# Expert results added by an accumulating scatter, with five weight slots, in a two-block transformer kernel

## The chip, the cores and the metric

The kernel runs on one core of a Trainium2 chip. The metric is the device time of one execution in microseconds. Three runs of the kernel before give a median of 3400.33 us (3399.72 to 3408.68).

## The reference

The input is 512 tokens of 1024 features, all in float32. A first block (sparse, sliding-window and forgetting attention, then a gated MLP with a convolution) is not touched by the change. A second block has two layers, and each ends in a mixture of experts. Per token a router picks 8 of 64 experts; an expert is a gated product of width 256. In short:

```python
for e, toks, ws in blocks:                      # tokens sorted by expert, in groups
    xb = x[toks]
    hb = silu(xb @ w_gate[e]) * (xb @ w_up[e])
    yb = (hb @ w_down[e]) * ws[:, None]
routed = segment_sum(yb, toks)                  # 8 results are added per token
shared = (silu(x @ ws_gate) * (x @ ws_up)) @ ws_down
x = layer_norm(ALPHA * x + gate2 * (routed + shared))
```

## The kernel before, in words

Each of the two layers goes through stages, each of them one block of instructions on every engine: token mixing (attention among it, `self_attention` through `attention`), `route_tokens`, `routed_experts` and `combine`.

**Routing.** `route_tokens` computes the router, a plan of passes on the chip itself, and the shared expert's hidden rows. A pass has 128 seats, one per partition. Passes come in rounds `r`: pass (r, 0) serves one expert with all 128 seats ("whole"), pass (r, 1) serves two experts with 64 seats each ("first" and "second"). The number of rounds is read from the plan at run time. Seats that hold no token carry an index past the end of the table.

**The rounds.** `routed_experts` runs the rounds in a loop on each engine; `both(r)` is the order written out by hand:

- POOL gathers each pass's token rows from a DRAM table `tokens` (`Passes.gather`, L2019) and scatters its results (L2857). Both are indirect DMAs of up to 128 rows of 4 KB; seats without a token are skipped by the bounds check. The scatter writes each result to a row of its own in the DRAM tensor `results`, which has 8 rows per token.
- PE turns the gathered rows (L2901), multiplies by gate and up (`up`, L2915), turns the hidden rows (L2926), multiplies by down (`down`, L2939) and finds the tokens of a later pass (L1997, L2000). In round r its order is up of (r, 0), down of (r-1, 1), turn, up of (r, 1), down of (r, 0), turn.
- ACT and DVE copy turned rows, form the hidden rows and weigh the results (L3007, L3085). DVE also computes the row numbers (`write_at`, L3079) in `weigh`.
- SP loads the weights: 2 MB for gate and up (`load_up`, L1953) and 1 MB for down (`load_down`, L1956) per expert, so 9 MB a round. There are three slots (`Experts.mem`), one each for whole, first and second. A load is issued as soon as PE has used the slot for the last time (L2803, `all_waited`). The first four loads are issued in `route_tokens` (`first_loads`), the next only when PE has used slot "whole" once.

PE waits for weights and results by semaphores; the POOL queue keeps the order gather (r+1, 0), scatter (r-1, 1), gather (r+1, 1), scatter (r, 0).

**The summing.** `combine` handles four tiles of 128 tokens. SP loads each tile's 8 rows a token in two halves of 2 MB (L3160). DVE adds four rows to one in `pair` (L3272, two rows to two; L3275, two to one). PE forms the shared expert's product (L3182, `shared`), adds the two row sums to it while turning them (L3189, `add`), turns the tile back to rows (L3197, `forward`) for the norm and, in the first layer, back to columns once more (L3210, `back`). DVE updates the residual (L3282), and takes the statistics. In the last layer POOL and DVE finish the rows and SP stores them.

Of the kernel before, what the change touches and what calls it, by code (L numbers as in the profile page):

```python
# [14 lines left out]
F32 = mybir.dt.float32  # L15
# [28 lines left out]
LISTS = (P, (TT + 1) * P, 1, 8, 64, 1, TT, TT)  # L44
# [12 lines left out]
def shape_constants():  # L57
# [44 lines left out]
    turns = TOP * token - T * TOP - TOP * np.arange(T // P, dtype=np.float32)[None, :]  # L102
    lists = np.concatenate([before, count, index, limits, steps, -1 - index, token - T, turns],
# [1819 lines left out]
class Experts:  # L1923
# [14 lines left out]
    def up(self, slot):  # L1938
        return self.mem[:, slot, 0:4 * DK * P].rearrange("p (h k n) -> p h k n", h=2, k=DK)

    def down(self, slot):
        return self.mem[:, slot, 4 * DK * P:6 * DK * P].rearrange("p (k n) -> p k n", k=2)

    def first_loads(self, sp, plan):


        es = [sp.value_load(plan[0:1, at:at + 1], min_val=0, max_val=EXPERTS - 1) for at in (0, P, P + 1)]
        for slot in range(3):
            self.load_up(sp, slot, es[slot])
        self.load_down(sp, self.WHOLE, es[0])  # L1950

    def load_up(self, sp, slot, e):
        sp.dma_start(self.mem[:, slot, 0:4 * DK * P], self.routed[e, :, 0:4 * DK * P]).then_inc(self.up_loaded[slot], 16)  # L1953

    def load_down(self, sp, slot, e):
        sp.dma_start(self.mem[:, slot, 4 * DK * P:6 * DK * P],  # L1956
                     self.routed[e, :, 4 * DK * P:6 * DK * P]).then_inc(self.down_loaded[slot], 16)
# [416 lines left out]
def route_tokens(prog, experts, passes, late_norms, mod, xT, rw, rb, shared_down, shared_down_loaded,  # L2374
# [9 lines left out]
    with ExitStack() as ctx:  # L2384
        hT = prog.sb(ctx, "hT_e", [P, DK, T])
        shared_up = prog.sb(ctx, "shared_up", [P, 2, DK, FF])
        rows_hat = prog.sb(ctx, "rows_hat", [P, TT, D])
# [26 lines left out]
        turn = prog.sb(ctx, "turn", [P, TT, EXPERTS])  # L2414
# [9 lines left out]
        with prog.stage("shared_loaded", "folded", "rows_turned", "stats_ready", "moments_ready", "root_ready", "rstd_ready",  # L2424
# [159 lines left out]
            def _(dve):  # L2584
# [9 lines left out]
                def shared_hidden(m):  # L2594
# [8 lines left out]
                                index.to_broadcast([P, 2])).then_inc(s["early"], 1)  # L2603
                dve.tensor_copy(info[:, :, :, 0], prog.absent.unsqueeze(2).to_broadcast([P, TT, EXPERTS])).then_inc(s["early"], 1)
# [126 lines left out]
                for i, (own, other) in enumerate((((1, 0), (0, 0)), ((0, 1), (1, 1)))):  # L2731
# [17 lines left out]
                passes.select(prog, dve, 0, one_of, [base[:, 0, 0:1]], seat, info)  # L2749
                link(dve.tensor_tensor_scan(turn[:, :, :].rearrange("p t e -> p (t e)"), prog.ones[:, 0:1].to_broadcast([P, TT * EXPERTS]),  # L2750
                                            sel[:, :, :].rearrange("p t e -> p (t e)"), 0.0, ALU.mult, ALU.add))
                tensors(turn[:, :, :], turn[:, :, :], sel[:, :, :], ALU.subtract)
                tensors(info[:, :, :, 1], turn[:, :, :], prog.turns.unsqueeze(2).to_broadcast([P, TT, EXPERTS]), ALU.add)
                dve.sem_inc(s["matched"], 1)
# [10 lines left out]
def routed_experts(prog, experts, passes, seat, info, plan, base):  # L2765
# [4 lines left out]
    with ExitStack() as ctx:  # L2770
        note, x, gathered, halves = passes.note, passes.x, passes.gathered, passes.halves
        share = prog.sb(ctx, "share", [P, P])
        write_at = ctx.enter_context(nc.sbuf_tensor(f"write_at_{prog.stages}", [P, 2], mybir.dt.uint32))
# [10 lines left out]
        with prog.stage("matched", "found", "noted", "read_noted", "turned", "copied_dve", "copied_act",  # L2784
                        "up_made_0", "up_made_1", "up_made_2", "silu_ready", "hid_ready", "hid_turned", "hid_copied",
                        "down_made_0", "down_made_1", "down_made_2", "write_noted", "y_dve", "y_act", "go", "shared_out", drains=False) as (block, s):
# [3 lines left out]
            whole, first, second = experts.WHOLE, experts.FIRST, experts.SECOND  # L2790

# [18 lines left out]
            @block.sync  # L2810
            def _(sp):
                def load_up(r, b):
                    es = experts_of(sp, r, b)
                    if past(r, 1):
                        all_waited(sp, up_made[b], r)
                    for i, e in enumerate(es):
                        experts.load_up(sp, b + i, e)

                def load_down(r, b):
                    es = experts_of(sp, r, b)  # L2820
                    if past(r, 1):
                        all_waited(sp, down_made[b], 2 * r)
                    for i, e in enumerate(es):
                        experts.load_down(sp, b + i, e)

                end = end_of(sp)
                load_up(1, 0)
                load_down(0, 1)
                load_up(1, 1)
                load_down(1, 0)  # L2830
                last = end + 1
                with sp.Fori(2, last) as r:
                    load_up(r, 0)
                    load_down(r - 1, 1)
                    load_up(r, 1)
                    load_down(r, 0)
                load_up(last, 0)
                load_down(end, 1)
                load_down(last, 0)

            @block.gpsimd
            def _(pool):
# [8 lines left out]
                def scatter(r, b):  # L2851
                    j = 2 * r + b
                    pool.wait_ge(s["write_noted"], j + 1)
# [3 lines left out]
                    pool.indirect_dma_start(d["results"],  # L2857
                                            bass.IndirectOffsetOnAxis(ap=write_at[:, b:b + 1], axis=0), y[:, b, :],
                                            None, bounds_check=last_row, oob_is_err=False).then_inc(scattered[b], 16)
# [3 lines left out]
                last_token, last_row = pool.to_reg(T - 1), pool.to_reg(TOP * T - 1)  # L2863
# [21 lines left out]
            def _(pe):  # L2885
# [19 lines left out]
                def up(r, b):  # L2905
# [7 lines left out]
                    for k in range(DK):  # L2913
                        for i, part in enumerate((ALL,) if b == 0 else halves):
                            made = pe.matmul(up_ps[part, b, :].rearrange("p (h n) -> p h n", h=2), xT[:, b, k, part],  # L2915
                                             experts.up(b + i)[:, :, k, :], start=(k == 0), stop=(k == DK - 1))
# [12 lines left out]
                def down(r, b):  # L2929
# [4 lines left out]
                    for side in range(2):  # L2934
                        if past(j, 1):
                            pe.wait_ge(s["y_dve"] if side == 0 else s["y_act"], j)
                        for k in range(2):
                            for i, part in enumerate((ALL,) if b == 0 else halves):
                                made = pe.matmul(y_ps[part, side, :], hidT[:, b, k * P + part.start:k * P + part.stop],  # L2939
                                                 experts.down(b + i)[:, k, side * 512:(side + 1) * 512],  # L2940
# [98 lines left out]
            def _(dve):  # L3039
# [34 lines left out]
                def weigh(r, b):  # L3074
                    j = 2 * r + b
                    dve.wait_ge(s["noted"], j + 1)
                    if past(j, 2):
                        dve.wait_ge(scattered[b], 16 * r)
                    dve.tensor_scalar(write_at[:, b:b + 1], note[:, bass.ds(j, 1), 0], float(T * TOP), None,  # L3079
                                      ALU.add).then_inc(s["write_noted"], 1)  # L3080
# [43 lines left out]
def combine(prog, passes, shared_down, hid, shared_loaded, xT, factor, gain, shift, rows_of_norm, out):  # L3124
# [7 lines left out]
    results = d["results"].rearrange("(t p r) n -> t p r n", p=P, r=TOP)  # L3132
    half_r = TOP // 2
    with ExitStack() as ctx:
        rows_sb = prog.sb(ctx, "rows_sb", [P, 2 * TT, half_r, D])
# [9 lines left out]
        with prog.stage(*[f"loaded_{j}" for j in range(2 * TT)], "halved", "paired", "turned", "updated", "rows_made",  # L3145
# [11 lines left out]
            def _(sp):  # L3157
                for j in range(2 * TT):
                    t, part = j // 2, j % 2
                    sp.dma_start(rows_sb[:, j, :, :],  # L3160
                                 results[t, :, part * half_r:(part + 1) * half_r, :]).then_inc(s[f"loaded_{j}"], 16)
                    if out is not None and j == 1:
# [13 lines left out]
            def _(pe):  # L3176
# [8 lines left out]
                def add(t, part):  # L3185
                    j = 2 * t + part
                    pe.wait_ge(s["paired"], j + 1)
                    for m in range(DK):
                        pe.matmul(sums(t, m), rows_sb[:, j, 0, m * P:(m + 1) * P], prog.ident[:, :], start=False,  # L3189
# [79 lines left out]
            def _(dve):  # L3269
                def pair(j):  # L3270
                    dve.wait_ge(s[f"loaded_{j}"], 16)
                    dve.tensor_tensor(rows_sb[:, j, 0:2, :], rows_sb[:, j, 0:2, :], rows_sb[:, j, 2:4, :],  # L3272
                                      ALU.add).then_inc(s["halved"], 1)
                    dve.wait_ge(s["halved"], j + 1)
                    dve.tensor_tensor(rows_sb[:, j, 0, :], rows_sb[:, j, 0, :], rows_sb[:, j, 1, :],  # L3275
                                      ALU.add).then_inc(s["paired"], 1)
# [25 lines left out]
                pair(1)  # L3302
                for t in range(1, TT):
                    pair(2 * t)
                    update(t - 1)
                    pair(2 * t + 1)
# [15 lines left out]
def second_block(prog, xT, all_mod, late, out):  # L3322
    nc, d = prog.nc, prog.dram
    with ExitStack() as ctx:
# [3 lines left out]
        prog.before, prog.count, prog.index, prog.limits, prog.steps, prog.behind, prog.absent, prog.turns = [  # L3328
# [5 lines left out]
        for l in range(LAYERS):  # L3334
# [4 lines left out]
            with ExitStack() as mixer:  # L3339
# [4 lines left out]
                with ExitStack() as heads:  # L3344
# [13 lines left out]
                                   [(w_sT[:, :, :], d["gating_weights"][l]), (b_wide[:, :, :], d["gating_shifts"][l])])  # L3358
# [5 lines left out]
            with ExitStack() as summed, ExitStack() as moe:  # L3364
# [15 lines left out]
                combine(prog, passes, shared_down, hid, shared_loaded, xT, mod[:, GATE2:GATE2 + DK], norms[:, 2, :],  # L3380
# [6 lines left out]
def build(nc, dram, out):  # L3387
# [3 lines left out]
    dram["results"] = nc.dram_tensor("results", [T * TOP, D], F32, kind="Internal").ap()  # L3391
# [47 lines left out]
```

## Time and profile before

| what | us |
|---|---|
| median of 3 runs | 3400.33 |
| the profiled execution, its own time | 3409.57 |
| its span, first to last instruction | 3407.8 |
| rounds of layer 0, from the first to the last issue of the experts' loads to the start of the sums | about 1560 to 2220 |
| the same in layer 1 | about 2697 to 3334 |
| sums of layer 0, sums of layer 1 | 2220 to 2281, 3334 to 3408 |

The profile is one execution. Stretches are given in microseconds from the span's start. An engine's busy time is what its instructions took; the DMA share is the mean busy share of the core's 16 DMA engines. The granted clock of TensorE is a share of its full speed.

### The profile page before, as it was taken

The page shows a single profiled execution, that of the slowest core. Times are in us where ns is not written, and L with a number is a line of the kernel's source. Part 1 is how long each engine was busy: PE and PEld are TensorE (multiplying, and loading weights), DVE is VectorE, ACT ScalarE, POOL GpSimd, SP SyncE. Part 2 cuts the span into 40 slices and gives each one's busy share as a digit, 9 for nine tenths or more (in the row PEclk, how much of TensorE's full clock was granted, in tenths as well). Part 3 has the DMA queues.
Part 4 walks back from the last instruction along what each step waited for, and adds up shares of the span by engine and source line. Part 5 has one row for each costly group of instructions (what it writes and reads, how often), then busy time and mean ns, then how long its engine had stood idle before and what let it go on. Part 6 is the DMA issues. An engine that isn't in the chain of part 4 may idle for free. (4 is left out here: it accounts for less than half of the span.)

```text
span 3407.8 us, 44751 instructions
## 1 busy us (share of the span) xinstructions
PE 3076.0 (90%) x14100; PEld 1994.2 (59%) x14101; DVE 1616.2 (47%) x4109; ACT 1002.7 (29%) x2087; POOL 257.2 (8%) x252
## 2 busy tenths in 40 slices
PE   7888999989999889989999898969899899999985
PEld 5555768878777767854444444467687444444434
DVE  3566566657566465444323233265634532332326
ACT  4565452333233344321111111133632211111111
POOL 0000000011000000000111111100000011111112
PEclk9888999999999999998999999979999799999997
DMA  5201126644543411316999999762131399999985
GB/s 193 94 2 50 53 66 191 210 161 153 175 161 130 132 29 48 113 38 245 415 403 410 393 414 406 316 279 60 29 93 57 150 403 409 406 410 392 401 344 244
DMA packets 263939, 739.23 MB, mean 217 GB/s; under 512 B 23123, under 2 KB 162647, under 8 KB 226547
## 3 DMA queue, kind: packets, MB, share of 16 engines
q1 hardware_dynamic: 211667, 619.88, 47.4%
q0 software_dynamic: 26784, 67.15, 5.0%
q10 hardware_dynamic: 25344, 50.33, 4.4%
q8 instruction: 83, 1.36, 0.2%
q14 instruction: 61, 0.50, 0.0%
HBM read 710.03 MB, written 57.67 MB: 225 GB/s over the span
## 5 line engine op out<-in xcount | busy, mean ns | idle before, releaser
L2915 PE MATMUL up_ps<-experts,x_turned 128*64 128x512 f32 (+1 forms) x2192 | 686.4, 626 | 87.1 <-DMA experts<-xperts_by_partition_dram 65.5
L324 DVE TENSOR_TENSOR pieces_lo<-weights,pieces_hi 128x512 fp32r<-128x512 f32 (+1 forms) x468 | 318.5, 686 | 425.6 <-ACT pieces_hi L318 424.9
L2915 PEld LDWEIGHTS up_ps<-experts,x_turned 128*64 128x64 f32 (+1 forms) x2192 | 261.2, 162 | 442.3 <-issue 436.4
L318 ACT CAST pieces_hi<-weights 128x512 fp32r<-128x512 f32 (+1 forms) x468 | 284.5, 615 | 567.4 <-PE gate_ps L336 175.9
L2939 PE MATMUL y_ps<-experts,hid_turned 128*64 128x512 f32 (+1 forms) x1096 | 338.3, 601 | 2.3 <-issue 2.3
L3070 DVE TENSOR_TENSOR hid_seats<-up_ps,gated 128x256 f32<-128x256 f32 x92 | 56.2, 611 | 556.5 <-ACT gated L2992 556.5
L334 PE MATMUL gate_ps<-h_hi,pieces_hi 128*128 128x512 f32 x624 | 249.5, 400 | 19.3 <-DVE pieces_lo L324 19.3
L2992 ACT ACTIVATE gated<-up_ps 128x256 f32<-128x256 f32 x92 | 35.3, 383 | 751.8 <-PE up_ps L2915 751.8
L335 PE MATMUL gate_ps<-h_lo,pieces_hi 128*128 128x512 f32 x624 | 246.6, 395 | 0.0
L336 PE MATMUL gate_ps<-h_hi,pieces_lo 128*128 128x512 f32 x624 | 246.5, 395 | 0.0
L2939 PEld LDWEIGHTS y_ps<-experts,hid_turned 128*64 128x64 f32 (+1 forms) x1096 | 115.2, 155 | 217.9 <-issue 217.9
L334 PE MATMUL products<-h_hi,pieces_hi 128*128 128x512 f32 x464 | 194.4, 419 | 34.5 <-DVE pieces_lo L324 34.5
L335 PE MATMUL products<-h_lo,pieces_hi 128*128 128x512 f32 x464 | 188.8, 407 | 0.0
L336 PE MATMUL products<-h_hi,pieces_lo 128*128 128x512 f32 x464 | 188.2, 406 | 0.0
L2857 POOL DMA_INDIRECT results<-y_seats,write_at x92 | 92.8, 1009 | 863.8 <-ACT y_seats L3007 863.8
L1989 DVE TENSOR_SCALAR seats<-lists,base,seat 128x64 fp32r<-128x64 f32 (+1 forms) x588 | 146.4, 324 | 20.6 <-issue 20.3
L3007 ACT ACTIVATE y_seats<-y_ps,share 128x512 f32<-128x512 f32 x92 | 63.3, 688 | 310.2 <-PE y_ps L2939 310.2
L334 PEld LDWEIGHTS gate_ps<-h_hi,pieces_hi 128*128 128x128 f32 x624 | 119.5, 192 | 45.1 <-DVE pieces_lo L324 20.5
L888 ACT ACTIVATE prob<-prob,low 128x512 f32<-128x512 f32 (+5 forms) x224 | 123.9, 553 | 70.2 <-DVE low L919 69.3
L3061 DVE COPY x_turned<-turn_ps 128x512 f32<-128x512 f32 x92 | 63.6, 691 | 161.4 <-PE turn_ps L2901 161.4
L336 PEld LDWEIGHTS gate_ps<-h_hi,pieces_lo 128*128 128x128 f32 x624 | 119.5, 191 | 25.8
L335 PEld LDWEIGHTS gate_ps<-h_lo,pieces_hi 128*128 128x128 f32 x624 | 119.8, 192 | 24.7
(467 smaller groups left out, 4940.9 us busy)
## 6 DMA issues: line engine op xcount, KB each, us to landing
experts<-xperts_by_partition_dram SPq DMA_DIRECT2D x137, 2048.0 KB, 15.1
experts<-xperts_by_partition_dram SPq DMA_DIRECT2D x137, 1024.0 KB, 17.1
ada_weights<-in_w_ada_dram ACTq DMA_DIRECT2D x48, 1024.0 KB, 5.3
rows_sb<-results SPq DMA_DIRECT2D x16, 2048.0 KB, 25.0
weights<-in_w_in_dram SPq DMA_DIRECT2D x57, 512.0 KB, 4.1
weights<-in_w_in_dram SPq DMA_DIRECT2D x12, 2048.0 KB, 11.8
weights<-in_w_out_dram SPq DMA_DIRECT2D x6, 2048.0 KB, 8.8
weights<-in_w_down_dram SPq DMA_DIRECT2D x8, 1408.0 KB, 6.2
```

Source lines behind the costliest of these rows:

```text
L318: act.copy(self.like(view, self.hi[:, i % self.BUFFERS, :, :]), view).then_inc(s["hi_ready"], 1)
L324: dve.tensor_tensor(lo, view, hi.bitcast(F32), ALU.subtract).then_inc(s["lo_ready"], 1)
L334: pe.matmul(bank, self.hi[:, b, k, :], x_hi[:, k0 + k, :], start=(start and k == 0), stop=False)
L335: pe.matmul(bank, self.hi[:, b, k, :], x_lo[:, k0 + k, :], start=False, stop=False)
L336: last = pe.matmul(bank, self.lo[:, b, k, :], x_hi[:, k0 + k, :], start=False, stop=(stop and k == n - 1))
L888: act.activation(prob[:, u % 6, 0:x["n"]], prob[:, u % 6, 0:x["n"]], ACT.Exp, bias=low[:, u % 8:u % 8 + 1], scale=-1.0, accum_out=mass[:, ...
L1989: last = dve.tensor_scalar(self.seats[:, b, t, part], prog.count[:, 0:part.stop - part.start], firsts[i], seat[:, t, bass.ds(e, 1)], ALU.a ...
L2857: pool.indirect_dma_start(d["results"], bass.IndirectOffsetOnAxis(ap=write_at[:, b:b + 1], axis=0), y[:, b, :], None, bounds_check=last_ro ...
L2915: made = pe.matmul(up_ps[part, b, :].rearrange("p (h n) -> p h n", h=2), xT[:, b, k, part], experts.up(b + i)[:, :, k, :], start=(k == 0), ...
L2939: made = pe.matmul(y_ps[part, side, :], hidT[:, b, k * P + part.start:k * P + part.stop], experts.down(b + i)[:, k, side * 512:(side + 1) ...
L3007: act.activation(y[:, b, 512:1024], y_ps[:, 1, :], ACT.Copy, scale=share[:, bass.ds(j, 1)]).then_inc(s["y_act"], 1)
L3061: dve.tensor_copy(xT[:, b, 0:4, :].rearrange("p k n -> p (k n)"), turn_ps[:, 0, :]).then_inc(s["copied_dve"], 1)
```

## The change

The scatter no longer writes each result to its own row. It adds the row to a sum in DRAM, with one DRAM tensor for the whole passes (640 rows) and one for the paired passes (1152 rows: a sum for the first expert's half, one for the second's). So three sums a token stand in place of eight rows. Seats without a token add to 128 spare rows, so that there is no bounds check and each scatter moves all 128 rows. The four sums tensors (two per layer) are cleared from a tile of zeros during the attention of their layer. A scatter waits until the scatter before it into the same tensor has landed.

```diff
 def scatter(r, b):
     j = 2 * r + b
+    if past(r, 1):
+        pool.wait_ge(scattered[b], 16 * r)
     pool.wait_ge(s["write_noted"], j + 1)
     pool.wait_ge(s["y_dve"], j + 1)
     pool.wait_ge(s["y_act"], j + 1)
-    pool.indirect_dma_start(d["results"], ... y[:, b, :],
-                            None, bounds_check=last_row, oob_is_err=False)
+    pool.indirect_dma_start(d[f"results_{experts.l}_{b}"], ... y[:, b, :],
+                            None, compute_op=ALU.add)
 
 def weigh(r, b):        # DVE
-    dve.tensor_scalar(write_at[:, b:b + 1], note[...], float(T * TOP), None, ALU.add)
+    dve.tensor_scalar(mark[:, b:b + 1], note[...], prog.none, prog.nowhere[:, b:b + 1], ALU.is_equal, ALU.mult)
+    dve.wait_ge(s["marked"], j + 1)
+    dve.scalar_tensor_tensor(out=write_at[:, b:b + 1], in0=note[...], scalar=prog.sums[:, b:b + 1], in1=mark[:, b:b + 1], ...)
```

The weights get five slots: whole and first have two each, taken in turn by the round's parity, second has one. On PE the slot is now picked by a register. The two more slots are also the memory in which `route_tokens` keeps its rows, its features and the shared expert's weights.

```diff
-self.mem = prog.sb(ctx, "experts", [P, 3, EXPERT])
+self.mem = prog.sb(ctx, "experts", [P, 5, EXPERT])
+def place(self, part, r):
+    return 2 if part == self.SECOND else 3 * (r & 1) + part
 
-with sp.Fori(2, last) as r:          # SP
-    load_up(r, 0); load_down(r - 1, 1); load_up(r, 1); load_down(r, 0)
+load_up(whole, 1, 0, one(1))
+load_down(first, 0, 0, pair[0]); load_down(second, 0, 0, pair[1])
+load_up(first, 1, 0, two(1)[0])
+both(0)
+with sp.Fori(1, end - 1) as r:
+    both(r)
+
+def both(r):                         # load_up(part, round, uses it waits for, expert)
+    n = r + 1
+    load_up(second, n, n, pair[1])
+    load_down(whole, n, r, one(n))
+    load_up(whole, n + 1, n, one(n + 1))
+    load_up(first, n + 1, n, two(n + 1)[0])
+    load_down(first, n, r, pair[0])
+    load_down(second, n, n, pair[1])
```

A load also waits until the last load of the same part has landed. `combine` reads three rows a token (a load of 1 MB and one of 0.5 MB per tile), adds two of them on DVE, and PE adds the third straight from its load:

```diff
-for j in range(2 * TT):
-    sp.dma_start(rows_sb[:, j, :, :], results[t, :, part * half_r:(part + 1) * half_r, :])
+for t in range(TT):
+    sp.dma_start(rows_sb[:, t, 0:2, :], shared_rows[t])
+    sp.dma_start(rows_sb[:, t, 2:3, :], own[t])
 
-def pair(j):
-    dve.tensor_tensor(rows_sb[:, j, 0:2, :], rows_sb[:, j, 0:2, :], rows_sb[:, j, 2:4, :], ALU.add)
-    dve.tensor_tensor(rows_sb[:, j, 0, :], rows_sb[:, j, 0, :], rows_sb[:, j, 1, :], ALU.add)
+def pair(t):
+    dve.tensor_tensor(rows_sb[:, t, 0, :], rows_sb[:, t, 0, :], rows_sb[:, t, 1, :], ALU.add)
```

The router's stage loses the three instructions that numbered a token's results (a scan, a subtraction, an addition, L2750 and after) and gains a copy at its start.

## Rows read from the trace of the kernel before

**Rows 1.** The page, part 2: busy share of the DMA engines in 40 slices.
```profile
DMA  5201126644543411316999999762131399999985
```

**Rows 2.** Busy time by stretch: PE, PEld, DVE, ACT, POOL, PE's clock, DMA share, GB/s.
```profile
1600.00:2175.00 575.00, 535.74 (x2141) 243.78 (x2138) 177.18 (x647) 83.04 (x172) 87.03 (x86) 0.98 0.99 407
2725.00:3300.00 575.00, 533.95 (x2133) 241.59 (x2133) 175.76 (x642) 82.36 (x171) 86.82 (x86) 0.97 0.98 402
...
1581.00:1592.00 11.00, 10.10 (x21) 4.62 (x21) 2.92 (x12) 0.32 (x2) 0.00 (x0) 0.71 0.02 7
```

**Rows 3.** The timeline of PE in layer 0: start us, us, what, idle before.
```profile
1601.05 3.70 PE L2939 MATMUL y_ps<-experts,hid_turned 128*128 128x512 f32 x8
...
1708.78 3.70 PE L2939 MATMUL y_ps<-experts,hid_turned 128*128 128x512 f32 x8
...
1733.76 3.70 PE L2939 MATMUL y_ps<-experts,hid_turned 128*128 128x512 f32 x8
...
1862.06 7.09 PE L2915 MATMUL up_ps<-experts,x_turned 128*64 128x512 f32 x32 [2.57 <-DMA experts<-xperts_by_partition_dram]
...
2192.93 3.70 PE L2939 MATMUL y_ps<-experts,hid_turned 128*128 128x512 f32 x8
```

**Rows 4.** What ended the idle time before line 2915: us in total, times.
```profile
  DMA experts<-xperts_by_partition_dram: 65.5, 29
```

**Rows 5.** DMA queues of the whole span: packets, MB, share of 16 engines.
```profile
q1 hardware_dynamic: 211667, 619.88, 47.4%
q0 software_dynamic: 26784, 67.15, 5.0%
```

**Rows 6.** Line 2857, the scatters: from issue to landing.
```profile
DMA to landing us min/median/max: 3.2/10.7/11.6
```

**Rows 7.** The timeline of SP at the start of the rounds of layer 0.
```profile
1591.93 0.35 SPq L1953 DMA_DIRECT2D experts<-xperts_by_partition_dram  x1
...
1601.35 0.86 SPq L1953 DMA_DIRECT2D experts<-xperts_by_partition_dram  x2
```

**Rows 8.** The timeline of the sums of both layers, PE and DVE.
```profile
2220.00 10.11 PE L3182 MATMUL banks<-hid_shared,shared_down 128*128 128x128 f32 x64 [5.89 <-PEq L246]
...
2273.63 1.04 PE L3197 MATMUL banks<-square,xT 128*128 128x128 f32 x8
...
3333.67 9.67 PE L3182 MATMUL banks<-hid_shared,shared_down 128*128 128x128 f32 x64 [5.68 <-PEq L246]
...
3360.53 2.28 DVE L3272 TENSOR_TENSOR rows_sb<-rows_sb 128x2048 f32<-128x2048 f32 x1
...
3362.84 1.22 DVE L3275 TENSOR_TENSOR rows_sb<-rows_sb 128x1024 f32<-128x1024 f32 x1
...
3364.12 2.05 PE L3189 MATMUL banks<-square,rows_sb 128*128 128x128 f32 x16 [0.81 <-DVE rows_sb L3275]
...
3366.01 3.74 PE L3182 MATMUL banks<-hid_shared,shared_down 128*128 128x128 f32 x32
...
3394.55 1.09 PE L3197 MATMUL banks<-square,xT 128*128 128x128 f32 x8 [1.66 <-ACT rows_hat L3240]
```

**Rows 9.** The timeline between the last scatter and the sums of layer 0.
```profile
2215.89 0.97 POOL L2857 DMA_INDIRECT results<-y_seats,write_at  x1 [3.91 <-ACT y_seats L3007]
...
2219.96 3.84 SPq L3160 DMA_DIRECT2D rows_sb<-results  x8
```

**Rows 10.** Busy time by stretch, as in rows 2: the attention of layer 1.
```profile
2389.00:2447.00 58.00, 54.67 (x494) 35.52 (x493) 42.57 (x134) 40.48 (x97) 0.00 (x0) 0.97 0.04 15
```

**Rows 11.** The timeline of PE and POOL around one scatter and the router's first find.
```profile
1557.12 7.03 PE L2523 MATMUL banks<-hT_e,shared_up 128*128 128x512 f32 x16
...
1564.05 0.64 PE L1997 MATMUL banks<-info,seats 128*128 x4
...
1859.80 1.01 POOL L2857 DMA_INDIRECT results<-y_seats,write_at  x1 [7.77 <-ACT y_seats L3007]
```

**Rows 12.** Line 1997, the matmuls with a register in their address: PE's register instructions.
```profile
L1997 PEldq FUSED_REGOPS  x188: 46/46/51, 1564.0 to 3279.8; - x188
```

More of the change, by code:

```diff
@@ L43 @@
 MAX_NORMED = 10
[L44 removed]
+LISTS = (P, (TT + 1) * P, 1, 8, 64, 1, TT, TT, 1, 2, 2)
+SUMS = 3
+SUM_ROWS = (T + P, 2 * T + P)
 N_ROWS = 32 + 2 * MAX_NORMED
@@ L101, in shape_constants @@
     steps = np.broadcast_to(np.concatenate([4 * np.arange(32) + 2, 3 * np.arange(32) + 1]).astype(np.float32), (P, 64))
-    turns = TOP * token - T * TOP - TOP * np.arange(T // P, dtype=np.float32)[None, :]
-    lists = np.concatenate([before, count, index, limits, steps, -1 - index, token - T, turns],
+    own = token - 4 * T
+    sums = T * np.stack([0 * index[:, 0], index[:, 0] // SEATS], axis=1) + 4 * T
+    nowhere = np.array([[T, 2 * T]]) + index - sums
+    lists = np.concatenate([before, count, index, limits, steps, -1 - index, token - T, own, 0 * index, sums, nowhere],
                            axis=1).astype(np.float32)
@@ L2811, in _, with load_up @@
             def _(sp):
[L2812 to L2824, printed above, removed]
+                def load_up(part, r, freed, e):
+                    if past(freed, 1):
+                        sp.wait_ge(up_of[part], freed)
+                        sp.sem_inc(s["asked"], 1)
+                    if part != second:
+                        sp.wait_ge(experts.up_loaded[part], 16 * r)
+                    sp.sem_inc(s["asked"], 1)
+                    experts.load_up(sp, part, r, e)
@@ L2826, in _, with load_down @@
+                def load_down(part, r, freed, e):
+                    if past(freed, 1):
+                        sp.wait_ge(down_of[part], 2 * freed)
+                        sp.sem_inc(s["asked"], 1)
+                    if part != second and past(r, 1):
+                        sp.wait_ge(experts.down_loaded[part], 16 * r)
+                    sp.sem_inc(s["asked"], 1)
+                    experts.load_down(sp, part, r, e)
                 end = end_of(sp)
-                load_up(1, 0)
-                load_down(0, 1)
@@ L2829, in _, with one, two @@
-                load_up(1, 1)
-                load_down(1, 0)
                 last = end + 1
-                with sp.Fori(2, last) as r:
[L2833 to L2839, printed above, removed]
+                def one(r):
+                    return experts_of(sp, r, 0)[0]
+                def two(r):
+                    return experts_of(sp, r, 1)
@@ new lines, in _ @@
+                load_down(first, 0, 0, pair[0])
+                load_down(second, 0, 0, pair[1])
+                load_up(first, 1, 0, two(1)[0])
+                both(0)
+                with sp.Fori(1, end - 1) as r:
+                    both(r)
+                pair = two(end)
+                load_up(second, end, end, pair[1])
+                load_down(whole, end, end, one(end))
+                load_up(whole, last, end, one(last))
+                load_down(first, end, end, pair[0])
+                load_down(second, end, end, pair[1])
@@ L2841, in _ @@
+                load_down(whole, last, end, one(last))
             @block.gpsimd
@@ L3121, in _, with combine @@
                 weigh(last, 0)
[L3124 removed]
+def combine(prog, l, passes, shared_down, hid, shared_loaded, xT, factor, gain, shift, rows_of_norm, out):
     nc, d = prog.nc, prog.dram
[L3132 to L3133 removed]
+    own, shared_rows = [d[f"results_{l}_{b}"][0:(b + 1) * T, :].rearrange("(a t p) n -> t p a n", a=b + 1, p=P)
+                        for b in range(2)]
     with ExitStack() as ctx:
[L3135 removed]
+        rows_sb = prog.sb(ctx, "rows_sb", [P, TT, SUMS, D])
         rows_hat = prog.sb(ctx, "rows_hat", [P, 2, D])
@@ L3144, in combine @@
         banks = prog.ps(ctx, "banks", [P, 8, T])
-        with prog.stage(*[f"loaded_{j}" for j in range(2 * TT)], "halved", "paired", "turned", "updated", "rows_made",
+        with prog.stage(*[f"loaded_{t}" for t in range(TT)], "paired", "turned", "updated", "rows_made",
                         "stats_ready", "moments_ready", "root_ready", "rstd_ready", "offset_ready", "normalised",
@@ L3157, in _ @@
             def _(sp):
-                for j in range(2 * TT):
[L3159 to L3162, printed above, removed]
+                for t in range(TT):
+                    sp.dma_start(rows_sb[:, t, 0:2, :], shared_rows[t]).then_inc(s[f"loaded_{t}"], 16)
+                    sp.dma_start(rows_sb[:, t, 2:3, :], own[t]).then_inc(s[f"loaded_{t}"], 16)
+                    if out is not None and t == 0:
                         for i in range(2):
@@ L3327, in second_block @@
         lists = prog.sb(ctx, "lists", [P, sum(LISTS)])
-        prog.before, prog.count, prog.index, prog.limits, prog.steps, prog.behind, prog.absent, prog.turns = [
+        prog.before, prog.count, prog.index, prog.limits, prog.steps, prog.behind, prog.absent, prog.own, prog.none, prog.sums, prog.nowhere = [
             lists[:, sum(LISTS[0:i]):sum(LISTS[0:i + 1])] for i in range(len(LISTS))]
@@ L3390, in build @@
     dram["tokens"] = nc.dram_tensor("tokens", [T, D], F32, kind="Internal").ap()
-    dram["results"] = nc.dram_tensor("results", [T * TOP, D], F32, kind="Internal").ap()
+    for l in range(LAYERS):
+        for b in range(2):
+            name = f"results_{l}_{b}"
+            dram[name] = nc.dram_tensor(name, [SUM_ROWS[b], D], F32, kind="Internal").ap()
     with ExitStack() as ctx:
```

95 lines of the change are left out of this document (52 added, 43 removed).

## The prediction

> **What bounds the kernel now.** I read the page first: its slices show two long stretches in which the DMA engines are at nine tenths or more [rows 1]. These are the rounds of the experts in the two layers. Next, the busy time by stretch: over 575 us of each layer's rounds the DMA share is 0.99 and 0.98, at 407 and 402 GB/s, while PE is busy 535.74 and 533.95 us [rows 2]. Then PE's timeline [rows 3]. Where PE finds its weights ready, a round takes 1733.76 - 1708.78 = 24.98 us. Over 22 rounds of layer 0 it takes (2192.93 - 1601.05) / 22 = 26.90 us. The difference is waits for weights like the 2.57 us before the paired up-product, and a lower clock after some of them. In total PE waits 65.5 us in 29 places for such loads [rows 4].
>
> So the rounds are bound by what the 16 DMA engines can carry, and PE is close behind: 24.98 us against 26.90. Waits for weights are not late issues that an earlier issue would cure: the engines have no free time in which an earlier load could move. Weights, gathers and scatters share this time, so whatever lengthens a scatter lengthens the round.
>
> **The price of a row.** The gathers and scatters move the 67.15 MB of the software queue, in 5.0% of 16 engines' span of 3407.8 us [rows 5]: 2726 us of engine time. That is 67.15 MB / 4096 B = 16,394 rows of 4 KB at 0.166 us each. The weights' queue pays the same per byte (619.88 MB in 47.4%, so 0.171 us for 4 KB), though it goes the other way. Half of the rows are scattered: 8 results x 512 tokens x 2 layers = 8192, in 92 scatters, so 89 of 128 seats hold a token. A scatter now takes 89 x 0.166 / 16 = 0.92 us of all engines.
>
> **The scatter after.** It moves all 128 rows, so a plain write would take 128 x 0.166 / 16 = 1.33 us. It also adds, which the trace does not show. The low end is the plain row, 0.166 us: then 92 x (1.33 - 0.92) = +37 us. Below it there is nothing, since the row must still be written. For the high end I take that each engine waits for a row's old value before it goes on. A scatter on quiet queues lands in 3.2 us [rows 6], for 8 rows on each engine, so a trip of one row is at most 0.40 us. With the write it is 0.566 us: 92 x (4.53 - 0.92) = +332 us. I take the value in between that is a row fetched and a row stored, which is what a gather and a scatter of that row cost together: 2 x 0.166 = 0.332 us. It is nearest because the old row lies in DRAM and must come through the same engine, while the weights' rows show that many transfers in flight hide the trips. So 128 x 0.332 / 16 = 2.66 us a scatter, and 92 x (2.66 - 0.92) = **+160 us**.
>
> What a row shows is one price for one read and one write. The Trainium skill ("Collectives: The Full Stack", section "The bandwidth ceiling: the fold count and why AG ≠ RS ≠ AR") says that an add inside a DMA needs two reads for one write, on the same read ring, and so about halves the rate. By the plain row the sum below would be 19 us less time than now, by this rule 104 us more. No run here shows it yet.
>
> **The five slots.** They let loads be issued up to a round earlier. Within the rounds that can only fill what is idle: 1% and 2% of 575 us, **-17 us** together. At the start there is more: after the first loads the engines sit idle from 1581 to 1592 (share 0.02, [rows 2]) until PE frees a slot and SP issues at 1591.93 [rows 7]; in layer 1 it is the same. The change issues 6 MB at the start of the stage, some 15.5 us of load at 407 GB/s, which bridges this gap. But the next load, the paired second expert's, still waits for PE's first paired up-product, until 1601.35 [rows 7]. From 1581 to 1596.5 the engines then work, and stand still for about 7 us until that load flows. I count 4 us of the 11 as won, **-8 us** for two layers. SP now also waits for the landing of the same part's last load. That load is a round old, and the batch before it keeps the engines busy: nothing, and the cover is the full queue.
>
> **The sums.** DVE now pays 2.28 + 1.22 us for each of 8 halves a layer; only four additions of 1.22 us stay [rows 8]. That is 23 us less of DVE, but PE is next. In layer 1, PE's own work up to the last turn is: shared products of two tiles 9.67, eight additions of 2.05 (16.4), two more products of 3.74 (7.5), three turns of 1.04 (3.1), and some 1.3 us of wait for the last update. From 3333.67 this ends at 3371.6. Now the last turn starts at 3394.55, so 23 us are won. In layer 0 the turn back adds 3 x 1.04, and some 1 us of wait for it: 2220.00 + 10.11 + 16.4 + 7.5 + 3.1 + 3.1 + 2.3 = 2262.5 against 2273.63, 11 us won. Together **-35 us**, rounded up. The loads shrink from 16.8 to 6.3 MB a layer and lie beside the first products of 10 us. The other bound, if PE's waits vanish too and DVE's full saving counts, is -46 us.
>
> **The rest.** The last scatter is not hidden: the sums start 4.07 us after its issue [rows 9]. It gets longer by its rows and the read, some 2 us a layer: **+4 us**. The clearing writes 7.3 MB a layer, 18 us at 407 GB/s, in an attention of 58 us in which the engines are busy 0.04 of the time [rows 10]: nothing. If that cover were gone it would cost 18 us a layer. DVE's additional instruction for the row numbers is nothing: the scatter waits for ACT's weighed rows last [rows 11]. The router's three instructions stand before the first find, but PE comes to that find out of its own product (7.03 us from 1557.12, find at 1564.05, [rows 11]): nothing either way. The new wait on POOL holds a scatter, and behind it the next gather, until the scatter of the round before has landed: 10.7 us now [rows 6], some 13 us then, against a round of 26.9: nothing. PE's slot in a register costs a register instruction like the 46 ns one of the find [rows 12], beside matmuls that run for 7 us in a row: nothing, unless there are many (below).
>
> **The sum.** 160 - 17 - 8 - 35 + 4 = +104 us on the profiled execution's 3409.57 us, that is 3514. It lies 9 us above the median of 3400.33, and none of the terms explains that, so I put the same 104 us on the median: **3504 us**.
>
> **The rivals.** *The add is free* (faster). The old row is read beside the new one, and an engine spends 0.166 us on both. It decides in the scatters, below a row price of 0.19 us: 92 x (8p - 0.92) must be under the 56 us won elsewhere. At the plain price the time is 3400 + 37 - 56 = 3381. For it: reads and writes are two ends of a transfer, and the rows show only their common price. Against it: engines at 0.99 have nothing left to hide a second fetch in.
>
> *Each row waits for its old value*: 0.566 us a row, 3400 + 332 - 56 = 3676. For it speaks that a sum must be read before it is written. Against it, that many rows are in flight at once in every other transfer.
>
> *PE becomes the bound by its slot registers.* A round has 36 products by a slot. With five register instructions of 46 ns each before every one, in the open, a round takes 24.98 + 8.3 = 33.3 us, 6.4 us more than now in some 45 rounds; with the scatters hidden and the sums' 35 us, 3400 + 288 - 35 = 3653. Against it: the find's register instruction does not show between its matmuls.
>
> *The slots do what they seem to do*, and end PE's 65.5 us of waits while the scatter stays cheap: that is the first rival again, since the waits can't end while the engines are full.
>
> **How the numbers follow.** The forecast (a price of 0.28 to 0.40 us a row, so 3465 to 3554) gets 0.58; free adds 0.24; waiting rows 0.10; PE's registers 0.03. The 0.05 left is a price near 0.19 us, where gain and loss cancel. A measurement of this kernel can tell about 0.3% from no change, 10 us. So faster is 0.24, the same 0.05, slower 0.71. The range of 8 in 10 goes from most of the free adds, 3378, to dear rows short of the full wait, 3600; the two far rivals and the tails lie outside.
>
> **What would show it.** The share of queue q0 grows from 5.0% to about 9% of the longer span; the rounds have a DMA share of 0.99 or 1.00 and take about 30 us; PE waits longer for weights than 65.5 us. The idle 11 us at the start of the rounds shrink. The last turn of the sums comes some 38 us after their start in layer 1 instead of 61. The forecast is wrong if the rounds take about 27 us, if q0 stays near 6 to 7% (adds free), or if PE is busy all of a longer round without waits for weights.

## The result, and the profile after

The changed kernel takes 3460.22 us (median of 4 runs, 3457.93 to 3461.76) against 3404.51 us of the kernel before, run beside it: 56 us more, a ratio of 1.0162 with a 95% interval of 1.014 to 1.0184. The profiled executions stand at 3461.29 and 3409.57 us. The direction was forecast; the size, +104 us, was nearly twice what came.

The page of the changed kernel, its DMA slices and queues, answers to [rows 1, 5]:

```profile
DMA  5201126644533432218999999951331499999995
q1 hardware_dynamic: 219923, 613.59, 46.1%
q0 software_dynamic: 26784, 81.82, 9.6%
```

The share of q0 is near the forecast 9%. The packets are as many as before, 26784, but a left-out row is a packet of 8 bytes or less, so the bytes grow: every scatter now carries all 128 rows. Engine time of an added row: 0.096 x 16 x 3459.1 = 5313 us, less 8192 gathered rows at 0.164 us (the plain row, from the run without the adding below) = 3970 us for 92 x 128 = 11,776 rows, **0.337 us** each. The forecast took 0.332.

Busy time by stretch (columns as in [rows 2]), the rounds of both layers and the gap at their start:

```profile
1600.00:2175.00 575.00, 506.49 (x1992) 223.63 (x1990) 179.29 (x640) 77.31 (x160) 105.45 (x80) 0.96 1.01 383
2775.00:3350.00 575.00, 499.98 (x1966) 220.35 (x1968) 177.29 (x635) 75.65 (x158) 104.82 (x80) 0.96 1.02 385
1581.00:1592.00 11.00, 9.56 (x21) 4.36 (x20) 3.83 (x15) 0.59 (x1) 0.00 (x0) 0.69 0.99 408
```

The DMA share went from 0.99 to 1.01. A share over 1 is read here as packets that overlap on one engine, and the packet records of a quiet adding scatter bear that out (the last one of layer 0 in add_seated, a run below): a row's packet lasts 0.328 us, and the next one in its chain ends 0.308 us later. So the 0.99 of before need not be the ceiling. Bytes a second fell from 407 to 383, and PE is busy 29 us less in the same 575 us. The gap at the start, 0.02 before, is filled. SP's timeline, which answers to [rows 7], shows why:

```profile
1581.04 0.35 SPq L1967 DMA_DIRECT2D experts<-xperts_by_partition_dram  x1
1582.75 0.96 SPq L1971 DMA_DIRECT2D experts<-xperts_by_partition_dram  x2
1585.09 18.12 SPq L1967 DMA_DIRECT2D experts<-xperts_by_partition_dram  x2
```

PE's timeline in layer 0, which answers to [rows 3]; the last two numbers of a line, where there are any, are the wait before it and what ended it:

```profile
1602.43 3.70 PE L2979 MATMUL y_ps<-experts,hid_turned 128*128 128x512 f32 x8
...
1698.26 5.27 PE L2979 MATMUL y_ps<-experts,hid_turned 128*64 x16 [4.71 <-DMA experts<-xperts_by_partition_dram]
...
1712.45 3.70 PE L2979 MATMUL y_ps<-experts,hid_turned 128*128 x8
...
2210.94 3.70 PE L2979 MATMUL y_ps<-experts,hid_turned 128*128 x8
2238.66 3.70 PE L2979 MATMUL y_ps<-experts,hid_turned 128*128 x8
```

22 rounds take (2238.66 - 1602.43) / 22 = 28.92 us each, against 26.90. From 1712.45 to 2210.94, once the loads made ahead are used up, it is 29.32. PE's waits for weights, which answer to [rows 4], first before the up-products, then before the down-products:

```profile
  DMA experts<-xperts_by_partition_dram: 23.7, 19
  DMA experts<-xperts_by_partition_dram: 100.0, 28
```

The sums and the last scatter, which answer to [rows 8, 9]:

```profile
2261.95 1.55 POOL L2897 DMA_INDIRECT results<-y_seats,write_at  x1 [3.46 <-ACT y_seats L3047]
2268.41 0.40 SPq L3203 DMA_DIRECT2D rows_sb<-results  x1
2268.45 8.88 PE L3225 MATMUL banks<-hid_shared,shared_down 128*128 128x128 f32 x64 [8.27 <-PEq L250]
...
2305.30 1.04 PE L3242 MATMUL banks<-square,xT 128*128 128x128 f32 x8
...
3409.37 10.09 PE L3225 MATMUL banks<-hid_shared,shared_down 128*128 128x128 f32 x64 [8.83 <-PEq L250]
...
3445.84 1.09 PE L3242 MATMUL banks<-square,xT 128*128 128x128 f32 x8 [1.68 <-ACT rows_hat L3285]
```

The last turn of layer 1 starts 36.5 us after the products, where it was 60.9. Of the two profiled executions the stages of the rounds lost 47.0 and 43.9 us, and the sums won 16.7 and 24.4. The stretch between them, with the clearing in it, took 415.79 us before and 415.92 after.

So the rounds did get longer, but they lost 91 us where the forecast's terms (160 - 25 + 4) make 139. The experiments look for the missing 48.

### The profile page after: what moved, and what is told of

It reads as the page before. It is cut to its first block and busy times, and to the rows that moved or that the text cites. A ratio compares the mean times of both kernels' runs of the same rounds, so it can differ in the third digit from the quotient of the medians.

```text
span 3459.1 us, 46869 instructions
## 1 busy us (share of the span) xinstructions
PE 3074.2 (89%) x14100; PEld 1976.9 (57%) x14101; DVE 1598.0 (46%) x4173; ACT 1002.7 (29%) x2087; POOL 310.2 (9%) x252
## 3 DMA queue, kind: packets, MB, share of 16 engines
q0 software_dynamic: 26784, 81.82, 9.6%
## 5 line engine op out<-in xcount | busy, mean ns | idle before, releaser
L2955 PE MATMUL up_ps<-experts,x_turned 128*64 128x512 f32 (+3 forms) x2192 | 661.2, 601 | 58.5 <-DVE x_turned L3101 34.8
L2955 PEld LDWEIGHTS up_ps<-experts,x_turned 128*64 128x64 f32 (+1 forms) x2192 | 245.7, 156 | 404.0 <-issue 404.0
L2979 PE MATMUL y_ps<-experts,hid_turned 128*64 (+3 forms) x1096 | 374.6, 673 | 102.8 <-DMA experts<-xperts_by_partition_dram 100.0
L2979 PEld LDWEIGHTS y_ps<-experts,hid_turned 128*64 128x64 f32 (+1 forms) x1096 | 124.9, 172 | 346.8 <-issue 346.8
L2897 POOL DMA_INDIRECT results<-y_seats,write_at x92 | 146.0, 1587 | 940.3 <-ACT y_seats L3047 940.3
L3129 DVE TENSOR_SCALAR y_seats<-y_ps,share 128x512 f32<-128x512 f32 x92 | 69.1, 751 | 163.6 <-PE y_ps L2979 163.3
```

What stands on the lines that cost most here:

```text
L2897: pool.indirect_dma_start(d[f"results_{experts.l}_{b}"], bass.IndirectOffsetOnAxis(ap=write_at[:, b:b + 1], axis=0), y[:, b, :], None, com ...
L3129: dve.tensor_scalar(y[:, b, 0:512], y_ps[:, 0, :], share[:, bass.ds(j, 1)], None, ALU.mult).then_inc(s["y_dve"], 1)
```

## The experiments

Two theories at first. **Theory 1**: part of an added row's time lies beside the weights' packets (the share over 1), and the slots are worth the 25 us of the forecast. **Theory 2**: the rows cost their whole engine time, and the slots recover far more idle time than the share of 0.985 in the steady rounds shows.

**slots_only**: the kernel before with the change's slots and order of loads (one line of the edit is shown).

```diff
-        self.mem = prog.sb(ctx, "experts", [P, 3, EXPERT])
+        self.mem = prog.sb(ctx, "experts", [P, 5, EXPERT])
 ...
```

> The kernel before with the five weight slots and the new order of loads alone; the plain scatter, the eight rows a token and the summing stage stay as before. Theory 1 (the slots are worth what the prediction gave them, 17 + 8 us, and the rest of what was missed is added rows whose time lies beside the weights'): 3404.5 - 25 = about 3380 us, rounds at 26.5 us. Theory 2 (the slots alone recover much more of the idle time than the share of 0.985 in the steady rounds shows; the trace after lost 49 us of idle engine time in the two stages, and its weight packets took 14 us less): 3404.5 - 49 to 63 = 3341 to 3356 us, rounds at 25.4 to 25.8 us, which is near the 25.2 us of the first rounds that TensorE sets.

3390.91 us, ratio 0.9964 (0.9951 to 0.9977): 14 us less. Theory 2 falls, and the forecast's 25 us were too many as well. PE's timeline of this kernel in layer 0:

```profile
1589.74 3.70 PE L2976 MATMUL y_ps<-experts,hid_turned 128*128 128x512 f32 x8
...
1716.03 3.70 PE L2976 MATMUL y_ps<-experts,hid_turned 128*128 x8
...
2172.33 3.70 PE L2976 MATMUL y_ps<-experts,hid_turned 128*128 x8
```

The first five rounds take 25.26 us each, on loads made ahead; the other 17 take 26.84, about the 26.90 of before. The slots lend time once a layer and hold no rate. (This profiled execution is the quickest of ten, 11 us under their median, but it is ahead by that much before the rounds begin: SP issues the first of the experts' loads at 1548.70, in the kernel before at 1559.99. So the rounds can be compared, the whole spans cannot.)

**sums_only**: the reverse edit on the kernel after, so that the adding scatter and the three sums are alone.

> The kernel after with three weight slots and the old order of loads: the adding scatter, the three sums and the short summing stage alone. By the terms of the prediction as the traces have since corrected them: 3404.5 + 160 (scatters) + 4 (the last of them) - 41 (summing stages) = about 3527 us. Theory 1 (the slots are worth 25 us, the added rows lie partly beside the weights): 3460 + 25 = about 3485 us. Theory 2 (the slots are worth 49 to 63 us): 3509 to 3523 us.

3472.22 us, ratio 1.0198 (1.0175 to 1.0221). The slots are worth 12 us here too. Scatters and sums together cost 67 us, and not the 123 us of the corrected terms. The sums won 41 us in the trace, so the missing part lies in the scatter.

**plain_all**: the kernel after with a plain scatter.

```diff
-                                            None, compute_op=ALU.add).then_inc(scattered[b], 16)
+                                            None).then_inc(scattered[b], 16)
```

> The kernel after with the adding taken out of the scatter: all 128 rows of each are written plainly to the same places. This leaves out the sum over the experts of a token. By the rows of the traces (0.336 us an added row, 0.160 us a plain one, 16 engines) it takes 92 x 128 x 0.176 / 16 = 130 us off the engines: 3330 us if the rounds follow the engines' time (26.0 us a round, still over TensorE's 25.2). Theory 1 (part of an added row's time lies beside the weights' packets): some 80 us or less, 3380 us or more.

3352.48 us, ratio 0.9852 (0.9833 to 0.9872): the adding costs **108 us**, of 127 by the page's rows (92 x 8 x (0.337 - 0.164)). That is between the two theories. The second thing this run tells was not asked of it. It writes all 128 rows, like the kernel after; slots_only writes the 89 filled ones, on average. It is 38 us faster, and the sums alone are worth 41. So the 39 additional rows of each scatter cost some 3 us, where by their number they cost 92 x 39 x 0.164 / 16 = 37.

Because the results are not added up, layer 1 of this run works on other numbers than the kernel after. So both readings are made again in layer 0 alone, from SP's first issue of the experts' loads to PE's first product of the sums, for slots_only, plain_all and the kernel after (its sums start at 2268.45, above):

```profile
1548.70 1.48 SPq L1963 DMA_DIRECT2D experts<-xperts_by_partition_dram  x3
...
2199.74 9.50 PE L3219 MATMUL banks<-hid_shared,shared_down 128*128 128x128 f32 x64 [5.89 <-PEq L246]
```

```profile
1556.22 1.47 SPq L1967 DMA_DIRECT2D experts<-xperts_by_partition_dram  x3
...
2208.59 8.86 PE L3225 MATMUL banks<-hid_shared,shared_down 128*128 128x128 f32 x64 [5.70 <-PEq L250]
```

```profile
1561.46 1.47 SPq L1967 DMA_DIRECT2D experts<-xperts_by_partition_dram  x3
```

These are 651.0, 652.4 and 707.0 us: 1.4 us for the additional rows and 54.6 for the adding in one layer, so the two readings hold there too. The rounds by stretch and q0 of plain_all:

```profile
1600.00:2175.00 575.00, 529.88 (x2167) 238.72 (x2167) 194.80 (x695) 84.55 (x175) 88.05 (x87) 1.00 1.01 419
q0 software_dynamic: 26784, 81.82, 6.1%
```

More bytes pass (419 GB/s, against 407 in the kernel before) in rounds that last as long as those of slots_only. So not every engine was full at 0.99. (The plain row: 0.061 x 16 x 3347.5 / 19,968 rows = 0.164 us.)

**add_seated**: the same question from the other side; empty seats are left out of the adding.

```diff
-                                            None, compute_op=ALU.add).then_inc(scattered[b], 16)
+                                            None, bounds_check=last_sum[b], oob_is_err=False, compute_op=ALU.add).then_inc(scattered[b], 16)
 ...
```

> The kernel after with a bounds check on the adding scatter, so that the empty seats (39 of 128 rows, on average) are left out instead of added into spare rows. By an added row's 0.336 us: 92 x 39 x 0.336 / 16 = 75 us less, about 3385 us. Theory 1 (the rows lie partly beside the weights): 45 us or less, 3415 us or more. A rival of both: a row left out by the bounds check costs as much as an added one, 3460 us.

3455.4 us, ratio 1.0151 (1.0132 to 1.0171): 5 us won of 75. In the profiled execution the rounds themselves won nothing: the first loads are issued at 1556.84 and the sums start at 2262.03, 705.2 us against 707.0 in the kernel after, and layer 1 lost 2.6. Both theories miss it. The rival, that a left-out row costs as much as an added one, has the time right, but not the engines: q0 and the DMA share fall, and the time stays.

```profile
q0 software_dynamic: 26784, 67.16, 7.7%
1600.00:2175.00 575.00, 506.35 (x1999) 223.47 (x1998) 178.47 (x637) 77.32 (x160) 105.33 (x80) 0.96 0.99 377
```

This gave **theory 3**: a round lasts as long as its fullest engine. Empty seats are the last rows of a pass. If successive rows share an engine, some engines have eight filled rows and others none, and leaving out rows of the latter saves nothing. The rivals: what counts is no row at all (A), or the rows are dealt out evenly already (B). To test it, the seats were put in another order, with a strided view in the comparison that assigns them; nothing else changes.

**slots_dealt, add_dealt, before_dealt, after_dealt**: on slots_only, add_seated and the kernels before and after.

```diff
-                last = dve.tensor_scalar(self.seats[:, b, t, part], prog.count[:, 0:part.stop - part.start], firsts[i],
-                                         seat[:, t, bass.ds(e, 1)], ALU.add, ALU.is_equal)
+                places = self.seats[:, b, t, part].rearrange("p (g i) -> p g i", i=8)
+                turns = prog.count[:, 0:part.stop - part.start].rearrange("p (i g) -> p g i", i=8)
+                last = dve.tensor_scalar(places, turns, firsts[i], seat[:, t, bass.ds(e, 1)], ALU.add, ALU.is_equal)
```

> The kernel of slots_only with another order of the seats: seat k of a pass goes to row 16 (k mod 8)... that is, successive seats go to successive groups of eight rows, so that the empty seats, until now the last rows of a pass, are spread evenly over the groups. Theory 3 (the 128 rows of a gather or scatter are shared out to the 16 DMA engines in groups of eight successive rows; a round lasts as long as the engine with eight filled rows, so that an empty row of before saved nothing): the fullest engine goes from 8 to 5.6 filled rows, 92 x 2.4 x (0.160 + 0.166) = 72 us of its time, of which some 0.85 came through in the runs so far: 3391 - 61 = about 3330 us, not below the 25.3 us a round that TensorE sets, 3336 us. Rival A (what counts is the mean over the engines, or something that is no engine's time): 3391 us, unchanged. Rival B (rows are dealt out one by one to the engines): the new order packs the empty seats on the same engines, and as before every round waits for the full ones: 3391 us or more.

> The kernel of add_seated (empty seats left out of the adding scatter by a bounds check) with the seats spread evenly over the groups of eight rows. Theory 3: 92 x 2.4 x (0.336 + 0.166) = 111 us off the fullest engine, some 0.85 of it in time: 3455 - 94 = about 3360 us. Rival A: 3455 us. Rival B: 3455 us or more.

> The kernel before with nothing but the seats spread evenly over the groups of eight rows (three slots, plain scatter, eight rows a token). Theory 3: 72 us off the fullest engine, some 0.85 of it in time, unless the waits of three slots take their place: 3404.8 - 61 = about 3344 us. Rival A: 3405 us. Rival B: 3405 us or more.

> The kernel after with nothing but the seats spread evenly over the groups of eight rows. All 128 rows of a scatter are still added, so only the gathers, which leave empty seats out, become even. Theory 3: 92 x 2.4 x 0.166 = 37 us off the fullest engine, some 0.85 of it in time: 3460 - 31 = about 3429 us. Rival A and rival B: 3460 us.

3399.98, 3465.61, 3408.49 and 3468.86 us: nothing won, 4 to 10 us lost. The strided comparison takes DVE longer, 349 ns in slots_dealt against 325 in slots_only (588 of them); that the loss comes from there was not shown. Theory 3 as put is wrong, in its mechanism or in its map of rows to engines. The map can be read where nothing else moves, in the last scatter of layer 0: 66 filled rows, 62 left out. The packet records do not name an engine, but they show how many rows are under way at once. In add_seated nine begin together and eight run side by side to the end: eight engines with eight rows each, one with two. In add_dealt ten begin together and again eight run to the end: eight with eight rows, two with one. So the new order had moved the empty seats from one half of the engines to another. Both patterns fit one map: of row 64a + 32b + 4c + d, a and c choose the engine; b and d are its eight rows. The Trainium skill ("DMA: Bandwidth & Descriptors", section "The descriptor swizzle") gives this map for a transfer that writes 128 partitions; the trace of this scatter, which reads them, agrees: eight engines and two rows of a ninth at work for 66 rows at the front.

**slots_even and add_even**: the seats by that map, on slots_only and add_seated.

```diff
+                q = (part.stop - part.start) // 32
+                places = self.seats[:, b, t, part].rearrange("p (q c d) -> p q c d", q=q, c=8)
+                turns = prog.count[:, 0:32 * q].rearrange("p (d q c) -> p q c d", q=q, c=8)
 ...
```

> The kernel of slots_only with the seats spread by another rule than in slots_dealt. The packets of quiet scatters show which rows share an engine: 66 filled rows at the front keep nine engines at work, eight of them with 8 rows and one with 2; spread as in slots_dealt they keep ten at work, eight with 8 rows and two with 1. Both fit rows p = 64 a + 32 b + 4 c + d with a and c choosing the engine, which means that slots_dealt and its three sisters moved no work between full and empty engines. Here seat k goes to c = k mod 8 first. Theory 3 (a round lasts as long as its fullest engine): a whole pass goes from 8 to about 5.6 rows on the fullest engine, a pass of two halves from 8 to about 7: per round 3.4 rows x (0.160 + 0.166) = 1.1 us of steady rounds of 26.9 us, in some 39 rounds: 3391 - 43 = about 3348 us. Rival A (what is paid for is a scatter, not its rows on the fullest engine): 3391 us, or 3400 as for slots_dealt.

> The kernel of add_seated (empty seats left out of the adding scatter) with the seats spread as in slots_even. Theory 3: per round 3.4 rows x (0.336 + 0.166) = 1.7 us of steady rounds of 29.3 us, in some 39 rounds: 3455 - 66 = about 3389 us. Rival A: 3455 us, or 3466 as for add_dealt.

slots_even: **3354.79 us**, ratio 0.9852 (0.9834 to 0.9871), 36 us less than slots_only, of 43 expected; add_even: 3399.91 us, ratio 0.9984 (0.9974 to 0.9994), 55 us less than add_seated, of 66. Rival A falls. The four runs with the other order are the control: the strided comparison takes 349 ns in slots_even too, and only the place of the empty seats differs from slots_dealt. From issue to landing of the scatters, least, median, most, for add_seated, add_dealt and add_even in turn:

```profile
DMA to landing us min/median/max: 6.0/12.3/14.8
```

```profile
DMA to landing us min/median/max: 6.1/12.4/13.6
```

```profile
DMA to landing us min/median/max: 4.7/11.8/13.0
```

The least is a quiet scatter; the last one of layer 0 alone takes 6.0, 6.1 and 4.7. In the kernel after, with all 128 rows, it takes 5.9. So half the rows left out save nothing, and the same number spread evenly saves 1.3 us. The plain scatter shows it as well: the least is 3.2 us in slots_only and 2.7 in slots_even. PE's timeline and waits of slots_even (before the up-products, then the down-products):

```profile
1597.13 3.70 PE L2978 MATMUL y_ps<-experts,hid_turned 128*128 128x512 f32 x8
...
1799.29 3.70 PE L2978 MATMUL y_ps<-experts,hid_turned 128*128 x8
...
2163.46 3.70 PE L2978 MATMUL y_ps<-experts,hid_turned 128*128 x8
```

```profile
  DMA experts<-xperts_by_partition_dram: 2.1, 3
  DMA experts<-xperts_by_partition_dram: 12.2, 15
```

Eight rounds at 25.27 us, 22 at 25.74 on average, and 14.3 us of waits for weights in the whole kernel: PE nearly sets the pace.

**before_even**: the same order of seats on the kernel before, alone.

> The kernel before with nothing but the seats spread as in slots_even: three slots, plain scatter, eight rows a token. Theory 3, by what slots_even measured (36 us less than slots_only) if the slots and the seats add up: 3404.8 - 36 = about 3369 us. If with three slots the rounds are held by waits for a free slot and not by the fullest engine, the gain is lost: 3405 us. If even engines make the extra slots needless, as much as slots_even: 3355 us.

3370.9 us, ratio 0.99 (0.9883 to 0.9916), as the sum of parts has it: the seats are worth 34 us with three slots and 36 with five, and the slots 16 us with even engines. The version to keep of those run is slots_even, 50 us faster than the kernel before and 105 faster than the change as made. Even with the seats spread, the adding scatter and its sums cost 45 us (add_even against slots_even).

## Why the prediction was right in direction and too large

- **What bounds the rounds**: the DMA engines, as said. But "the 16 DMA engines can carry" was a mean, and a round waits for the fullest. The share of 0.99 [rows 2] hid engines with less to do.
- **The number**: 3460 lies within the range of 8 in 10, but 5 us under the 3465 to 3554 that the forecast gave for a price of 0.28 to 0.40 us a row, although the price itself came out at 0.337. So the price was right, and what was added up from it was not.
- **The scatter, +160 us**: this is the term that was mis-sized. As engine time of a row the 0.332 us held (0.337 measured). The Trainium skill ("Collectives: The Full Stack", section "The bandwidth ceiling: the fold count and why AG ≠ RS ≠ AR") says of a reduce-scatter between cores that the add inside the DMA takes two reads for a write and about halves the rate; the trace of this scatter agrees, 0.337 against 0.164 us. What failed is the step "a scatter now takes 89 x 0.166 / 16 = 0.92 us of all engines". The prediction itself put a quiet scatter at 8 rows on each engine and then charged for 5.6. The 39 rows that were left out had saved engine time where it was not short. Of the 37 us for writing them, plain_all against slots_only shows about 3. The other 123 us, for the adding, came to 108 (plain_all against the kernel after), and some 5 of these are the last scatters, a term of their own below. About 20 us of engine time did not become time; whether they lie beside other packets (the share of 1.01) or in the rounds that PE sets was not settled.
- **The five slots, -25 us**: 14, 12 and 16 us in three pairs of runs. The start of the rounds, counted as 8, gave about all of it: five rounds of 25.26 us in place of 26.90 are 8 us a layer. The 17 us within the rounds did not come, since the later rounds of slots_only take 26.84. That what shows as 1 and 2% idle is the emptier engines, which no earlier load helps, fits this; no run shows it by itself.
- **The sums, -35 us**: 41 in the profile, 16.7 and 24.4 against 11 and 23 forecast. PE is next, as said: in layer 0 it is busy 35.83 of the 36.85 us from the first product to the last turn.
- **The last scatter, +4 us**: from its issue to the sums 6.46 us against 4.07, so +4.8 for two layers.
- **The parts at nothing**: the clearing is hidden, as said, and so is the wait for the scatter of the round before (12.4 us to landing, in rounds of 28.92). PE's slots in registers are not quite free: where PE waits for nothing a round takes 25.29 us (slots_only, plain_all) against 24.98 [rows 3].
- **The rivals**: free adds fell by plain_all, rows that each wait for their old value by 0.337 us a row where 0.566 was needed, PE's registers by 0.3 us a round where 8.3 were.

The parts as run: 3 (rows) + 108 (adding, with the last scatters) - 14 (slots) - 41 (sums) = +56 us. They must add up to what was measured, because the 3 was found as a difference; so the sum is no check of them. Against the forecast, scatters and last scatters came to 111 us where 164 were counted, 53 less; the slots gave 11 less and the sums 6 more than counted. That is the missing 48; the miss of the slots hid a part of the scatters'.

## What to carry to other kernels

A mean DMA share near 1 does not say that every engine is full: where the rows of a transfer can be left out, ask which engine each row falls to, and spread the filled ones, before paying for more buffers. A row added in DRAM by the DMA costs two plain rows of engine time, so where the rounds are bound by these engines it must save more than that elsewhere. Price such a transfer by its fullest engine, not by its bytes over sixteen.

## What the runs showed of the hardware that was not expected

- The 128 rows of an indirect scatter fall to the engines by rows 4c + d and 32 further on, not by eight in a row nor one by one: a quiet adding scatter of 66 rows lands in 6.0, 6.1 or 4.7 us by the order of its seats (add_seated, add_dealt, add_even).
- The mean busy share of the DMA engines can exceed 1 (1.02 in the rounds after).
- An adding scatter keeps POOL for 1.59 us where the plain one takes 1.01 (L2897 in the kernel after and in plain_all), though no other engine of the rounds waits for that.
